# Splitting the first expert's down weights beside the output projection, and loading the next expert's gate and down weights earlier

### What does this kernel compute?

```python
mix = concatenate([o_mla, o_d], -1) @ w_o             # w_o: 1024 x 1024
x   = layer_norm(ALPHA * x + mix, ln1_g, ln1_b)
scores = sigmoid(x @ w_router)                        # router, top-1 group, top-2 experts inside it
for e in range(16):
    h = silu(x @ w_gate[e]) * (x @ w_up[e])           # w_gate, w_up: 1024 x 512
    y = y + gates[:, e:e+1] * (h @ w_down[e])         # w_down: 512 x 1024
x = layer_norm(ALPHA * x + y, ln2_g, ln2_b)
```

### What was edited?

The D weights of expert 0 are split earlier: ScalarE makes the high part of unit t behind the scaling of row tile t, and VectorE makes the low parts of D0, D1, G0 and G1 behind the layer norm of row tiles 1, 2, 3 and 4 (a new helper `low0`), and those of G2, G3, D2 and D3 behind the last tile. The loads of expert 1's D and G units are issued in between the stores of the rows. `ax0` and one `x1T` move onto `rawU2` and `rawU3`, so that units 2 and 3 of the first U are loaded only when the logits are done and one of the `ax` buffers is stored. In the expert loop, ScalarE makes the high parts of D and of the gathered rows (`x_high`) ahead of the copy of the result (`rows`), and VectorE splits the half of the gathered rows between the first and the second unit of D.

```diff
--- before.py
+++ after.py
@@ -380,8 +380,8 @@
 
     ln1g_sb = at("ln1g_sb", 30, [P, D])
     ln1b_sb = at("ln1b_sb", 34, [P, D])
-    ax = [at(f"ax{i}", (38, 198)[i], [P, D]) for i in range(2)]
-    x1T = [at(f"x1T{i}", (202, 46)[i], [P, KD, P]) for i in range(2)]
+    ax = [at(f"ax{i}", (102, 198)[i], [P, D]) for i in range(2)]
+    x1T = [at(f"x1T{i}", (202, 106)[i], [P, KD, P]) for i in range(2)]
     X1_BANKS = ((0, 1), (5, 6))
 
     raw = {X: [at(f"raw{X}{i}", 78 + 16 * n + 4 * i, [P, 2 * FF]) for i in range(4)] for n, X in enumerate("GUD")}
@@ -1656,8 +1656,8 @@
             sp.wait_ge(s_pv, DT)
             sp.dma_start(wr_sb[:], w_router.rearrange("(c p) n -> p c n", p=P)).then_inc(s_rt, 16)
             sp.dma_start(br_sb[:], bcast(b_router, NE)).then_inc(s_rt, 16)
-            for X in "UD":
-                for i in range(4):
+            for X, units in (("D", range(4)), ("U", range(2))):
+                for i in units:
                     sp.dma_start(unit_dst(X, i), unit_src(X, 0, i)).then_inc(s_raw[X][i], 16)
             sp.wait_ge(s_zrow, 1)
             sp.dma_start(x1_rows[TOK:TOK + 1, :], ax[1][0:1, :]).then_inc(s_zst, 16)
@@ -1673,23 +1673,34 @@
             for t in range(3):
                 store_x1(t)
                 store_ax(t)
+            def load_next(X, i):
+                sp.wait_ge(s_lo[X], i + 1)
+                sp.dma_start(unit_dst(X, i), unit_src(X, 1, i)).then_inc(s_raw[X][i], 16)
+
             store_x1(3)
+            load_next("D", 0)
             store_x1(4)
+            load_next("D", 1)
             sp.wait_ge(s_o, 24)
             sp.dma_start(unit_dst("G", 3), unit_src("G", 0, 3)).then_inc(s_raw["G"][3], 16)
             store_ax(3)
             store_x1(5)
+            load_next("G", 0)
+            load_next("G", 1)
             store_ax(4)
+            load_next("G", 2)
+            load_next("G", 3)
+            load_next("D", 2)
+            load_next("D", 3)
+            sp.wait_ge(s_log, NT)
+            sp.wait_ge(s_stored[0], 16 * (NT // 2))
+            for i in (2, 3):
+                sp.dma_start(unit_dst("U", i), unit_src("U", 0, i)).then_inc(s_raw["U"][i], 16)
             store_ax(5)
             sp.wait_ge(s_zst, 32)
             for i in range(2):
                 sp.wait_ge(s_stored[i], 16 * (NT // 2))
             sp.wait_ge(s_x1st, 16 * NT)
-
-            for i in range(4):
-                sp.wait_ge(s_lo["G"], i + 1)
-                sp.dma_start(unit_dst("G", i), unit_src("G", 1, i)).then_inc(s_raw["G"][i], 16)
-
 
             sp.wait_ge(s_o, 24)
             sp.wait_ge(s_log, NT)
@@ -1795,8 +1806,9 @@
                 if t == 3:
                     x1_turned(4)
                 x1_scaled(t)
+                act.wait_ge(s_o, 12)
+                high0("D", (t,))
                 if t < 3:
-                    act.wait_ge(s_o, 12)
                     high0("G", (t,))
             act.wait_ge(s_o, 24)
             high0("G", (3,))
@@ -1812,8 +1824,6 @@
             act.wait_ge(s_ax, NT)
             act.wait_ge(s_x1t, 2 * NT)
             high0("U", range(4))
-            act.wait_ge(s_stored[0], 16 * (NT // 2))
-            high0("D", range(4))
 
         @block.gpsimd
         def _(pool):
@@ -1868,6 +1878,12 @@
         @block.vector
         def _(dve):
             front_dve(dve)
+
+            def low0(X, i):
+
+                dve.wait_ge(s_hi[X], i + 1)
+                nc.vector.tensor_tensor(wl_[X][i][:], raw[X][i][:], f32(wh_[X][i][:]), ALU.subtract).then_inc(s_lo[X], 1)
+
             dve.wait_ge(s_ln1w, 32)
             for t in range(NT):
                 for hf in range(2):
@@ -1886,10 +1902,12 @@
                 dve.wait_ge(s_rstd, NT + t + 1)
                 nc.vector.scalar_tensor_tensor(out=res[:, t, :], in0=res[:, t, :], scalar=rstd[:, t:t + 1], in1=ln1b_sb[:],
                                                op0=ALU.mult, op1=ALU.add).then_inc(s_x1, 1)
-
-            for i in range(4):
-                dve.wait_ge(s_hi["G"], i + 1)
-                nc.vector.tensor_tensor(wl_["G"][i][:], raw["G"][i][:], f32(wh_["G"][i][:]), ALU.subtract).then_inc(s_lo["G"], 1)
+                if 1 <= t < 5:
+                    low0("DDGG"[t - 1], (t - 1) % 2)
+
+            for X in "GD":
+                for i in (2, 3):
+                    low0(X, i)
 
             tt, ts = nc.vector.tensor_tensor, nc.vector.tensor_scalar
             stt, reduce = nc.vector.scalar_tensor_tensor, nc.vector.tensor_reduce
@@ -2106,10 +2124,9 @@
                     sp.dma_start(unit_dst(X, i), unit_src(X, e, i)).then_inc(s_raw[X][i], 16)
 
 
-            for X in "UD":
-                for i in range(4):
-                    sp.wait_ge(s_lo[X], i + 1)
-                    sp.dma_start(unit_dst(X, i), unit_src(X, 1, i)).then_inc(s_raw[X][i], 16)
+            for i in range(4):
+                sp.wait_ge(s_lo["U"], i + 1)
+                sp.dma_start(unit_dst("U", i), unit_src("U", 1, i)).then_inc(s_raw["U"][i], 16)
             load("U", 2)
             for i in range(4):
 
@@ -2287,10 +2304,10 @@
                 silu(t)
                 if not last:
                     high("G", t + 1)
-                rows(t - 1)
                 high("D", t, (0, 1))
                 if not last:
                     x_high(t + 1, 0)
+                rows(t - 1)
 
             x_high(0, 0)
             x_high(0, 1)
@@ -2344,19 +2361,16 @@
             def iteration(t, last):
                 x_low(t, 1)
                 hidden(t - 1)
-                if first_iteration(t):
-                    low_part("D", 0, (0, 1))
-                    h_low(0)
-                    low_part("D", 0, (2, 3))
-                else:
+                if not first_iteration(t):
                     low_part("D", t - 1, (2, 3))
-                    h_low(t - 1)
+                h_low(t - 1)
                 low_part("U", t)
                 if not last:
                     low_part("G", t + 1)
-                low_part("D", t, (0, 1))
+                low_part("D", t, (0,))
                 if not last:
                     x_low(t + 1, 0)
+                low_part("D", t, (1,))
 
             def gate_slot(j):
                 return psum[7][:, j * MAX_TILES:(j + 1) * MAX_TILES]
```

### What does the profiler show before the change?

The page is one execution under the profiler, slowest core; times in us unless marked ns, Lnnn a source line. Parts: engine busy times, 40 slices in busy tenths (PEclk is TensorE's granted clock), DMA queues, the critical chain, the costliest instruction groups (busy, mean ns, idle before and its releaser), DMA issues. The chain is left out here.

```text
span 803.8 us, 12631 instructions
## 1 busy us (share of the span) xinstructions
PE 731.7 (91%) x3799; PEld 605.2 (75%) x3799; DVE 584.3 (73%) x975; ACT 482.3 (60%) x874; POOL 266.3 (33%) x292
## 2 busy tenths in 40 slices
PE   3999989998899789999998299999999999999985
PEld 3898878777778577777788277888887777777862
DVE  6974355545554676777676879999989888888857
ACT  3334345445554565666135447888878778888735
POOL 3133256554655243334421114222322222222111
PEclk9999999999999969999997599999999999999998
DMA  9724320222025593122734749999999999999863
GB/s 344 252 90 139 110 79 2 80 66 66 1 66 181 182 342 109 35 94 79 261 137 186 272 145 361 390 375 388 397 388 374 379 373 368 389 378 376 303 212 157
DMA packets 71484, 179.35 MB, mean 223 GB/s; under 512 B 11687, under 2 KB 28071, under 8 KB 71444
## 3 DMA queue, kind: packets, MB, share of 16 engines
q1 hardware_dynamic: 66692, 166.34, 54.8%
q0 software_dynamic: 4752, 12.51, 6.3%
HBM read 153.20 MB, written 30.42 MB: 228 GB/s over the span
## 5 line engine op out<-in xcount | busy, mean ns | idle before, releaser
L2325 DVE TENSOR_TENSOR eDl<-rawD,eDh 128x1024 fp32r<-128x1024 f32 x68 | 80.3, 1222 | 12.3 <-ACT eDh L2254 12.1
L1266 POOL TENSOR_SCALAR me<-me,mrec 128x512 f32<-128x512 f32 (+1 forms) x48 | 64.9, 1355 | 55.4 <-DVE mrec L1445 55.4
L2325 DVE TENSOR_TENSOR eUl<-rawU,eUh 128x1024 fp32r<-128x1024 f32 x68 | 78.8, 1221 | 4.2 <-ACT eUh L2254 2.5
L2325 DVE TENSOR_TENSOR eGl<-rawG,eGh 128x1024 fp32r<-128x1024 f32 x64 | 75.4, 1223 | 6.8 <-ACT eGh L2254 6.2
L2449 POOL DMA_INDIRECT acc_rows<-yg,idx_s x16 | 29.7, 1858 | 134.5 <-ACT yg L2279 134.5
L2254 ACT ACTIVATE eGh<-rawG 128x1024 fp32r<-128x1024 f32 x64 | 65.5, 1058 | 7.0 <-DMA rawG<-in_w_gate 5.3
L1072 ACT ACTIVATE pT_h<-bank 128x512 fp32r<-128x512 f32 (+1 forms) x48 | 25.3, 526 | 73.8 <-PE bank L782 73.8
L1451 DVE TENSOR_TENSOR pT_l<-bank,pT_h 128x512 fp32r<-128x512 f32 (+1 forms) x48 | 28.9, 602 | 50.2 <-ACT pT_h L1072 50.2
L2254 ACT ACTIVATE eDh<-rawD 128x1024 fp32r<-128x1024 f32 x64 | 64.0, 1056 | 0.0
L2168 PE MATMUL bank<-eGh,xgT_h 128*128 128x512 f32 x136 | 56.6, 417 | 7.8 <-DVE xgT_l L2330 6.7
L2254 ACT ACTIVATE eUh<-rawU 128x1024 fp32r<-128x1024 f32 x64 | 62.8, 1051 | 0.0
(11 more groups left out here) (343 smaller groups left out, 2156.4 us busy)
## 6 DMA issues: line engine op xcount, KB each, us to landing
rawG<-in_w_gate SPq DMA_DIRECT2D x68, 512.0 KB, 15.2
rawU<-in_w_up SPq DMA_DIRECT2D x68, 512.0 KB, 12.1
rawD<-in_w_down SPq DMA_DIRECT2D x68, 512.0 KB, 13.4
wb_raw<-in_w_in SPq DMA_DIRECT2D x8, 512.0 KB, 4.6
wo_raw<-in_w_o SPq DMA_DIRECT2D x8, 512.0 KB, 7.7
xln_rows<-res SPq DMA_DIRECT2D x6, 512.0 KB, 3.8
dqk_high<-st_h SPq DMA_DIRECT2D x8, 384.0 KB, 2.3
dqk_low<-st_l SPq DMA_DIRECT2D x8, 384.0 KB, 3.3
```

The lines of the kernel that those rows point to most:

```text
L1266: nc.gpsimd.tensor_scalar(e, e, mrec[:, g % NSB:g % NSB + 1], None, ALU.mult).then_inc(m_p, 1)
L2325: nc.vector.tensor_tensor(wl_[X][i][:], raw_of(X, t, i)[:], f32(wh_[X][i][:]), ALU.subtract).then_inc(s_lo[X], 1)
```

### How fast was the old version?

| | before |
|---|---|
| median of 3 runs (lowest to highest) | 807.73 us (806.52 to 808.02) |
| profiled execution, its own time / its span | 805.57 us / 803.8 us |
| mean granted TensorE clock | 0.965 |
| busy: TensorE, VectorE, ScalarE, GpSimd | 731.7, 584.3, 482.3, 266.3 us |
| moved by the DMA engines | 179.35 MB, mean 223 GB/s |
| DMA in the 13 slices from 482 to 743 us | 90% or more of each, 361 to 397 GB/s |
| one low part of D (VectorE) / one high part of D (ScalarE) | 1222 ns / 1056 ns |
| share of the last chain: TensorE, DMA, VectorE, ScalarE | 17%, 16%, 6%, 2% |

### Faster or slower?

The kernel now needs 1.8% more time.

The changed kernel takes 822.92 us (median of 6 runs, 821.25 to 824.45), against 807.88 us before (median of 6 runs). The ratio is 1.0181, with a 95% interval from 1.0161 to 1.0200: it is slower by 15 us. The profiled execution has a span of 819.4 us against 803.8 us.

What follows compares the result with a forecast made beforehand. TensorE, waiting for VectorE's adds, paces the output projection; weight loads limit the expert loop. 807.7 + 9 (stalls) + 1 (clock) - 5 (loop) gives near 813 us; predicted 813.0, range 808.5 to 819.0.

Steps and rivals of the forecast that it cites:

- The mechanism: Output projection: VectorE's D splits wait for ScalarE's high parts, delaying the adds that TensorE's products wait for; 9 us lost.
- The clock behind the gaps: Output projection: about 1 us more lost if TensorE's clock dips in the two gaps.
- the expert loop was to give back 5 us: Expert loop: D of expert 1 leaves the saturated stretch, four D splits leave the first iteration; 5 us back in all.
- The first stall: Output projection, third row tile: VectorE stalls 4.2 us for D0's high part, then splits for 1.2 us.
- a stage forecast to lose 9 to 10 us: Output projection: 9 us lost to waits for D's high parts, about 1 us more if TensorE's clock dips.
- The forecast's strongest way to the other side: Whole kernel: D stalls cost only the first 5 us, the loop regains all of 7 us, giving 805.5 us; faster 0.08.

### Why was the prediction wrong?

The change made the kernel slower, as forecast, but by 15.0 us and not by 5: 822.92 us against 813.0 us, outside the range of 808.5 to 819.0 us. The mechanism was right; three terms of its sum were wrong. The clock behind the gaps was put at 1 us and cost 4.3 us, the late first gather was not in the sum and cost 2.7 us, and the expert loop was to give back 5 us and gave 2.9 us.

**The main cause is a wait across engines, and the forecast named it.** VectorE's splits of D0 and D1 stand between the adds that free TensorE's banks, and ScalarE makes their inputs only after it has handled the rows of a tile, which TensorE transposes behind products that wait for those same adds: a ring of three engines. VectorE stalls 4.1 and 7.4 us, TensorE 4.6 us twice. With ScalarE making those two high parts first, and the splits left where the change put them, the kernel took 808.67 us, and the stage from the first add of the output projection to the router shrank from 60.2 to 48.1 us (48.0 before the change). The place of the splits was nearly free; what cost 12.3 us was the place of what they read.

**The first stall came out as computed.** The forecast had a wait of 4.2 us and the next products, those of the fourth row tile, starting at 410.0 us; measured were 4.1 us and 410.9 us, in a run that was 0.9 us late already when the stage began.

**The clock was mis-sized.** The forecast allowed 1 us for TensorE's clock behind the two gaps. After standing still for 4.6 us each time, TensorE ran at a granted clock of 0.50 (the lower level, 1.2 GHz), and the 24 products behind the gaps took 7.1 and 8.3 us instead of 5.6 us at 1.00 (2.4 GHz): 1.5 and 2.8 us, 4.3 us together. The first part is inside the ring, so it also lengthened VectorE's second stall: the products behind it began 11.2 us late and not 9. (Another 0.25 us of that is a misread row: the products that the forecast had starting at 405.4 us in the kernel before started at 405.14 us.) With the slow products behind the second gap the stage was 14.0 us late, and 1.7 us came back in its last products, which ran at a higher clock than before. That is why a stage forecast to lose 9 to 10 us lost 12.3. In two other runs with the same code here the two gaps cost 2.8 and 1.8 us, and 1.6 and 1.5 us, so the 1 us was too small in all three. The page "TensorE: Matmul & The Clock Gate" of the Trainium skill, section "Part 1: The HAM clock gate", gives 426.7 ns from start to start of 512-column products at the lower level and 215.7 ns at the higher; the trace agrees at the lower level (0.43 us), and shows 0.23 us at the higher.

**The first gather was not in the sum at all.** The change delays two U loads and a row store in SyncE's list, and the four loads of expert 2's G stand behind them. They moved from 6.4 us to 1.4 us ahead of the first gather of rows, which landed after 7.1 us instead of 4.3 us, while the expert stage waits for it: 2.7 us. Held back until the gather had landed, they let it land after 4.3 us again; the kernel still took 821.63 us, and by its timeline TensorE then began the expert stage only when the held loads had been issued. So the 2.7 us are read from the trace, and no run won them back. The page "DMA: Bandwidth & Descriptors" of the Trainium skill, section "Issuing engines are not separate DMA queues", says that DMAs started by different engines run on the same 16 DMA engines and interleave; this trace agrees, with a gather started by GpSimd that took 2.8 us longer beside loads started by SyncE.

**The loop gave back 2.9 us, not 5.** The first period shrank by 1.4 us (19.2 to 17.8 us, and 17.8 us also with the old order of the loop put back); the forecast had about 1 us there, for the four D splits that left it. The other periods gave 1.5 us together, where the forecast had counted on D of expert 1, 2 MB, leaving a stretch in which the DMA engines are saturated. But part of it left a stretch in which they are not. The same 19 us around the first tile's hidden rows, in the kernel before and after (length, busy time of TensorE, its weight loads, VectorE, ScalarE and GpSimd, granted clock, DMA share, GB/s):

```profile
469.00:482.00 13.00, 11.95 (x57) 9.58 (x56) 11.26 (x15) 7.53 (x11) 3.06 (x4) 1.00 0.26 89
482.00:488.00 6.00, 6.00 (x30) 5.08 (x29) 6.00 (x6) 6.00 (x8) 0.00 (x0) 1.00 0.92 288
```
```profile
486.00:499.00 13.00, 11.95 (x56) 9.57 (x56) 8.74 (x12) 7.54 (x11) 1.51 (x4) 1.00 0.08 23
499.00:505.00 6.00, 6.00 (x31) 5.07 (x30) 6.00 (x7) 6.00 (x8) 0.00 (x0) 1.00 0.73 231
```

Before, 2.9 MB moved there (13 us x 89 GB/s + 6 us x 288 GB/s), after 1.7 MB. The queue had run dry: the next U load must wait for the low part of the U unit before it, early D or not, and SyncE waited 16.6 us for it. So only about 0.9 of the 2.1 MB became a lead, by estimate about 2.3 us at 380 GB/s. That this lead is what the later periods gained is not shown by a run of its own.

**The new order in the loop neither won nor cost.** The forecast put no price on it. It makes the copy of the result late, and with it the scatter, the next gather, and the tile: 18.2 to 18.5 us for each tile from the fourth to the fourteenth. With the old order put back the tiles ran at 17.8 us for longer and then at 18.8 us, and the sum of the loop was 289.0 us instead of 288.5 us. On the kernel before, the new order alone gave 809.43 us against 808.6 us, a ratio of 1.0012 (0.9989 to 1.0035); there one tile of 21.8 us offset a faster pace in the later ones. That the weight loads, and not the order, set when the loop ends fits these sums and a DMA share of 90% or more, but no run shows it by itself.

**The forecast's strongest way to the other side did not come about.** It had the stalls cost only 5 us and the loop regain 7 us; the stalls did not stay at 5, and its own terms add up to 805.7 us, not 805.5.

**What stays open.** The three parts that are told above come to 12.1 us (12.3 + 2.7 - 2.9) of the 15.0 us. The trace of the changed kernel has 3.4 us more: 0.9 us ahead of the stage, 1.0 us in the first tile and 1.5 us at the end of the kernel. In the last two the granted clock was low for longer (0.76 instead of 1.00 in the comparable 3 us of the first tile; 0.67 instead of 1.00 over the last down products). The three variants of the changed kernel took 20.6, 20.9 and 21.3 us for the first tile (20.7 before, 21.7 in the changed kernel) and 32.9, 32.9 and 33.4 us for the end (33.0 before, 34.5 in the changed kernel), so most of these 2.5 us seems to belong to that one execution. How much of the 3.4 us the change causes is not shown.

### What carries over to other kernels?

When work is put into an in-order list between operations that free another engine's buffers, look up where its input is made, in the producer's own list: splits that by themselves lengthened the stage by 0.1 us stalled a ring of engines by 12 us, because the producer of their inputs stood behind work that waited for that ring. Price a new gap on TensorE with the slower products behind it, and count them again for each turn of the ring. And count an earlier load as a gain only for the bytes that leave a stretch where the DMA engines are busy: check which wait holds the next load back.

### What did the runs show of the hardware?

What a gap cost behind itself differed from one time to the next. Six gaps of TensorE in three runs were of the same length (4.57 to 4.63 us). The 24 products behind them, 5.6 us at a granted clock of 1.00, took between 7.1 and 8.4 us, and the longer time stood behind the second gap in one run and behind the first in another. In the changed kernel the products ran at the slow spacing of 0.43 us for 3.1 us behind the first gap and for 5.7 us behind the second.

The first indirect gather of rows landed after 4.3 us when no load was issued beside it, and after 7.1 us beside four loads of 512 KB that had been issued 1.4 us ahead of it. In the saturated loop of the changed kernel a gather landed after 8.7 us (median of 13).
